# Separate buffer rings for table tiles and gathered rows, and another split of the weighted rows

**Trace summary.** The page is one execution under the profiler, slowest core; times in us unless marked ns, Lnnn a source line. Parts: engine busy times, 40 slices in busy tenths (PEclk is TensorE's granted clock), DMA queues, the critical chain, the costliest instruction groups (busy, mean ns, idle before and its releaser), DMA issues.

```text
span 2433.4 us, 22741 instructions
## 1 busy us (share of the span) xinstructions
PE 2059.8 (85%) x7874; PEld 1331.3 (55%) x7874; DVE 1416.8 (58%) x3213; ACT 549.4 (23%) x1524; POOL 940.6 (39%) x814
## 2 busy tenths in 40 slices
PE   6999999877699988877788799998898888886546
PEld 6777666566566664656576794443574333332212
DVE  0111134355878865789866779755557656445555
ACT  1111024312011111224321572000571111010111
POOL 2000000000335553657541503434373655566776
PEclk9999998789797888976898558999999999998779
DMA  5221333256676787988785706978687999999999
GB/s 155 104 104 69 121 143 138 78 208 216 207 277 210 251 318 267 383 301 286 271 302 208 293 4 209 351 292 330 220 273 258 370 349 365 339 362 390 357 385 345
DMA packets 190626, 614.89 MB, mean 253 GB/s; under 512 B 18096, under 2 KB 18096, under 8 KB 190512
## 3 DMA queue, kind: packets, MB, share of 16 engines
q0 software_dynamic: 111168, 403.64, 46.0%
q1 hardware_dynamic: 76400, 202.92, 22.5%
q10 hardware_dynamic: 2944, 6.89, 0.8%
HBM read 610.22 MB, written 3.15 MB: 252 GB/s over the span
## 4 chain that ended last, share of the span: by engine, by line
PE 60%; DVE 10%; POOL 9%; issue 9%; DMA 9%; ACT 2%; another core or an unknown queue 2%; ACTq 0%; SPq 0%; DVEq 0%; POOLq 0%
PE ps L1659 59%; POOL sb_arena L631 7%; DVE sb_arena L1147 3%; DMA sb_arena<-in_peer_u,sb_idx 2%; POOL sb_wring L631 2%; DMA sb_arena<-in_peer_v 2%; DMA sb_wring<-in_peer_v 1%; DMA sb_wring<-in_w_out 1%; DMA sb_gains<-in_norm_g 1%; DMA sb_wring<-in_peer_u,sb_idx 1%; DMA sb_wring<-in_peer_v,sb_idx 1%; DVE sb_arena L1599 1%; DMA sb_arena<-in_peer_v,sb_idx 1%; DMA sb_wring<-in_w_in 0%
## 5 line engine op out<-in xcount | busy, mean ns | idle before, releaser
L631 POOL DMA_INDIRECT sb_arena<-in_peer_u,sb_idx x405 | 523.1, 1292 | 1153.1 <-DVE sb_idx L1137 617.9
L1659 PE MATMUL ps<-sb_arena 128*128 128x64 f32 (+9 forms) x2576 | 654.0, 414 | 93.7 <-DMA sb_arena<-in_peer_v 39.7
L1659 PEld LDWEIGHTS ps<-sb_arena 128*128 128x128 f32 (+4 forms) x2576 | 437.5, 223 | 301.5 <-issue 211.3
L1659 PE MATMUL ps<-sb_arena,sb_wring 128*128 128x256 f32 (+2 forms) x2816 | 540.7, 354 | 45.7 <-issue 37.9
L1147 DVE CUSTOM_DVE_ANT_0 sb_arena<-sb_arena 128x1024 f32<-128x1024 f32 x405 | 480.8, 1221 | 105.9 <-DMA sb_arena<-in_peer_u,sb_idx 102.1
L1659 PEld LDWEIGHTS ps<-sb_arena,sb_wring 128*128 128x128 f32 x2816 | 473.2, 203 | 101.1 <-issue 44.4
L1659 PE MATMUL ps<-sb_wring,sb_arena 128*128 128x512 f32 (+3 forms) x1072 | 467.1, 594 | 53.3 <-DMA sb_wring<-in_peer_v 21.8
L1659 PEld LDWEIGHTS ps<-sb_wring,sb_arena 128*128 128x128 f32 (+1 forms) x1072 | 207.5, 196 | 301.4 <-issue 231.8
L631 POOL DMA_INDIRECT sb_arena<-in_peer_v,sb_idx x166 | 177.1, 1067 | 139.1 <-DVE sb_coef L1147 73.5
L1659 PE MATMUL ps<-sb_arena,sb_poolw 128*128 128x512 f32 (+1 forms) x388 | 181.8, 605 | 34.4 <-DMA sb_arena<-in_peer_v,sb_idx 28.3
L631 POOL DMA_INDIRECT sb_wring<-in_peer_u,sb_idx x107 | 132.2, 1235 | 113.6 <-PE ps L1659 89.5
(11 more groups left out here) (239 smaller groups left out, 1352.7 us busy)
## 6 DMA issues: line engine op xcount, KB each, us to landing
sb_wring<-in_w_in SPq DMA_DIRECT2D x52, 1024.0 KB, 7.4
sb_arena<-in_peer_v SPq DMA_DIRECT2D x70, 512.0 KB, 12.2
sb_wring<-in_peer_w_q SPq DMA_DIRECT2D x32, 1024.0 KB, 7.4
sb_wring<-in_peer_v SPq DMA_DIRECT2D x58, 512.0 KB, 11.7
sb_wring<-in_w_o SPq DMA_DIRECT2D x16, 1024.0 KB, 7.0
sb_wring<-in_w_out SPq DMA_DIRECT2D x8, 1024.0 KB
sb_arena<-in_peer_u,sb_idx POOLq DMA_INDIRECT x405
sb_arena<-in_x ACTq DMA_DIRECT2D x8, 512.0 KB, 8.0
```

What stands on the lines that cost most here:

```text
L631: nc.gpsimd.indirect_dma_start(gathered[buf(n)], None, table, bass.IndirectOffsetOnAxis(ap=idx[:, t, at_:at_ + 1], axis=0))\
L1659: return nc.tensor.matmul(o, l, r, start=start, stop=stop)
```

**Timings so far.**

| What | us |
|---|---|
| Median of 3 runs | 2436.73 |
| Lowest and highest | 2421.6, 2440.57 |
| The profiled execution's own time | 2435.17 |
| Its span | 2433.4 |
| TensorE busy | 2059.8 (85%) |
| VectorE busy | 1416.8 (58%) |
| GpSimd busy | 940.6 (39%) |

**Reference program.**

```python
best_s, best_pos = lax.top_k(cand_s.reshape(TOKEN_BLOCK, PEER_HEADS, k * k), k)
idx = jnp.take_along_axis(cand_i.reshape(TOKEN_BLOCK, PEER_HEADS, k * k), best_pos, axis=-1)
g = jax.nn.softmax(best_s, axis=-1)
pre = jnp.einsum('td,thkd->thk', xt, u[idx], preferred_element_type=jnp.float32)
coef = (g * jax.nn.gelu(pre, approximate=False)).astype(v.dtype)
return jnp.einsum('thk,thkd->td', coef, v[idx])
```

**Change tried.** The tiles get a ring of six buffers. Gathered rows get a ring of twelve, and sixteen buffers at first, four of them early row buffers (the rank scratch moves away from there). From head 24's `v` rows on, all buffers are one ring again. The `u` rows of heads 16 to 18 go between the first builds, those of head 24 between the second. VectorE adds all 16 `v` rows of heads 18 to 23; heads 24 to 31 stay shared by odd and even rows. TensorE runs the 64 first tiles, the second builds with heads 16 and 17, the 64 last tiles and then the shared heads, with nothing between the tiles. The `acc_done` semaphore is replaced by waits on `d_used` and `v_used`.

```diff
-        rank = cut(layer_end, 2, TG * H * TOPK)
+        rank = cut(after, 2, TG * H * TOPK)
...
-        SEQ = [("u", 16), ("u", 17)]
-        for m in range(18, 23):
-            SEQ += stream(12) + [("u", m)]
-        SEQ += stream(4) + [("b", 0), ("u", 23), ("v", 16), ("v", 17)]
-        for m in range(24, 29):
-            SEQ += [("u", m)] + stream(12) + [("v", m - 6)]
-        SEQ += [("v", 23), ("u", 29)] + stream(4) + [("v", k) for k in range(24, 27)]
-        SEQ += [("u", 30), ("v", 27), ("v", 28), ("u", 31), ("v", 29), ("v", 30), ("v", 31)]
+        FIRST_TILES = [("d", i) for i in range(HALF)]
+        LAST_TILES = [("d", i) for i in range(HALF, NK)]
+        BEFORE = [("u", k) for k in range(16, 24)]
+        BESIDE = [("b", 0), ("u", 24), ("v", 16), ("v", 17)]
+        LATER = [item for k in range(25, 31) for item in (("u", k), ("v", k - 7))]
+        LAST = [("v", 24), ("v", 25), ("v", 26), ("u", 31)] + [("v", k) for k in range(27, CHUNKS)]
+        SEQ = BEFORE + BESIDE + LATER + LAST
+        WITH_FIRST, WITH_SECOND = (16, 17, 18), (24,)
...
-        OPEN = place["d", NK - 1] + 1
+        ROWS = LATE + NK
+        OPEN = place["v", 24]
         def on_vector(k, j):
-            return k not in WITH_BUILD and j % 2 == 1
+            return k not in WITH_BUILD and (n_of(k) < OPEN or j % 2 == 1)
...
-        first_ring = list(KEYS) + list(RING)
-        second_ring = list(OVER) + list(SCORES) + first_ring
+        tile_ring = list(RING)[:-2]
+        row_ring = list(KEYS) + list(RING)[-2:]
+        opening = list(KEYS) + list(range(4)) + list(RING)[-2:]
+        last_ring = list(OVER) + list(SCORES) + tile_ring + row_ring
...
# VectorE
+                first_rows = dots(16)
+                for _ in range(len(KEYS) + 4):
+                    next(first_rows)
+                yield from tops_of(18)
+                third_rows = dots(18)
+                between = chain(first_rows, dots(17), tops_of(19), third_rows)
+                for b in range(BUILDS):
+                    picks(b)
+                    next(between)
+                for _ in between:
+                    pass
...
# TensorE
-            for kind, k in SEQ:
-                if kind == "d":
-                    dense(k)
-                elif kind == "b":
...
+            for i in range(HALF):
+                dense(i)
+            between = [weighted(k_) for k_ in WITH_BUILD]
+            for b in range(BUILDS):
+                build(BUILDS + b)
+                next(between[0 if b < TOPK else 1])
+            for i in range(HALF, NK):
+                dense(i)
+            for kind, k in LAST:
+                if kind == "v":
                     for _ in weighted(k):
                         pass
```

More of the change, by code:

```diff
@@ L1 @@
 from contextlib import ExitStack
+from itertools import chain
 import numpy as np
@@ L200, in build @@
         pick_j = [cut(skT_at + n * PICK * P, PICK, P) for n in range(2)]
-        rank = cut(layer_end, 2, TG * H * TOPK)
-        rank_u = cut(layer_end + 2 * TG * H * TOPK, 2, TG * H * TOPK).bitcast(U32)
+        rank = cut(after, 2, TG * H * TOPK)
+        rank_u = cut(after + 2 * TG * H * TOPK, 2, TG * H * TOPK).bitcast(U32)
         x2r = cut(tb, TG, D)
@@ L252, in build @@
         u_used = sem("u_used"); v_used = sem("v_used"); vector_used = sem("vector_used"); gelu_done = sem("gelu_done")
-        coef_done = sem("coef_done"); diag_done = sem("diag_done"); acc_done = sem("acc_done")
+        coef_done = sem("coef_done"); diag_done = sem("diag_done");
         acc_read = sem("acc_read"); out_sent = sem("out_sent")
@@ L257, in build @@
         d_used = sem("d_used")
-        tile_landed = {b: sem(f"tile{b}") for b in list(KEYS) + list(RING)}
+        tile_landed = {b: sem(f"tile{b}") for b in RING}
         plan, index = [], {}
@@ L467, in build @@
         EARLY = [("u", k) for k in range(EARLY_CHUNKS)]
-        SEQ = [("u", 16), ("u", 17)]
-        tiles = iter(range(NK))
-        def stream(n):
-            return [("d", next(tiles)) for _ in range(n)]
-        for m in range(18, 23):
-            SEQ += stream(12) + [("u", m)]
-        SEQ += stream(4) + [("b", 0), ("u", 23), ("v", 16), ("v", 17)]
-        for m in range(24, 29):
-            SEQ += [("u", m)] + stream(12) + [("v", m - 6)]
-        SEQ += [("v", 23), ("u", 29)] + stream(4) + [("v", k) for k in range(24, 27)]
-        SEQ += [("u", 30), ("v", 27), ("v", 28), ("u", 31), ("v", 29), ("v", 30), ("v", 31)]
+        FIRST_TILES = [("d", i) for i in range(HALF)]
[6 more added lines that the diff above has]
+        WITH_FIRST, WITH_SECOND = (16, 17, 18), (24,)
         WITH_BUILD = (16, 17)
         order_of_dmas, place = [], {}
-        for kind, k in EARLY + SEQ:
+        for kind, k in EARLY + FIRST_TILES + LAST_TILES + SEQ:
             place[kind, k] = len(order_of_dmas)
@@ L488, in build, with n_of @@
         LATE = EARLY_CHUNKS * TOPK
-        OPEN = place["d", NK - 1] + 1
+        ROWS = LATE + NK
+        OPEN = place["v", 24]
         def on_vector(k, j):
-            return k not in WITH_BUILD and j % 2 == 1
+            return k not in WITH_BUILD and (n_of(k) < OPEN or j % 2 == 1)
+        def n_of(k):
+            return place["v", k]
         v_at, taken = {}, {False: 0, True: 0}
@@ L507, in buf @@
                 return n % EARLY_BUFS
+            if n < ROWS:
+                return tile_ring[(n - LATE) % len(tile_ring)]
+            if n < ROWS + len(opening):
+                return opening[n - ROWS]
             if n < OPEN:
-                return first_ring[(n - LATE) % len(first_ring)]
-            return second_ring[(n - OPEN) % len(second_ring)]
+                return row_ring[(n - ROWS - len(opening)) % len(row_ring)]
+            return last_ring[(n - OPEN) % len(last_ring)]
         uses, count_of, had, seen = {}, {}, {}, {}
@@ L556, in _ @@
             table = a["peer_v_2"][0]
-            for n in range(LATE, GATHERS):
-                kind, i, _ = order_of_dmas[n]
-                if kind == "d":
-                    wait_buffer(sp, n)
-                    sp.dma_start(gathered[buf(n)], table[i * P:(i + 1) * P, :]).then_inc(tile_landed[buf(n)], 16)
+            for n in range(LATE, ROWS):
+                i = n - LATE
+                wait_buffer(sp, n)
+                sp.dma_start(gathered[buf(n)], table[i * P:(i + 1) * P, :]).then_inc(tile_landed[buf(n)], 16)
             sp.wait_ge(x2_sent, 16 * TG)
@@ L1041, in _ @@
                 elif kind == "v" and m not in WITH_BUILD:
-                    if m == CHUNKS - LAG:
+                    if m == LAST[LAST.index(("u", CHUNKS - 1)) + 1][1]:
                         exp_soft(CHUNKS - 1)
@@ L1179, in finish @@
             def finish(t):
-                dve.wait_ge(acc_done, t + 1)
                 if t < TG:
+                    dve.wait_ge(d_used, NK)
                     dve.wait_ge(x2_back, 16 * TG)
+                else:
+                    dve.wait_ge(v_used, sum(not on_vector(k, j) for k in range(EARLY_CHUNKS, H * t + H)
+                                            for j in range(TOPK)))
                 mine = sum(on_vector(k, j) for k in range(EARLY_CHUNKS, H * t + H) for j in range(TOPK))
@@ L1210, in experts @@
                     yield
-                k_top, k_w = 2 * H + 3, 2 * H
+                k_top, k_w = 2 * H + 4, 2 * H
+                first_rows = dots(16)
[9 more added lines that the diff above has]
+                    pass
                 for kind, k in SEQ:
                     if kind == "u":
[L1214 to L1229, removed]
+                        if k not in WITH_FIRST + WITH_SECOND:
+                            for _ in range(3):
+                                if k_top < CHUNKS and k_top < k + 5:
+                                    yield from tops_of(k_top)
+                                    k_top += 1
                             yield from dots(k)
@@ L1234, in experts @@
                     elif kind == "b":
-                        rows_ = dots(23)
+                        between = chain(*[dots(k_) for k_ in WITH_SECOND])
                         for b in range(BUILDS):
                             picks(BUILDS + b)
-                            if b < TOPK:
-                                next(rows_)
+                            for _ in range(2):
+                                next(between, None)
                     elif kind == "v" and k not in WITH_BUILD:
@@ L2118, in dense @@
                 last.then_inc(d_used, 1)
-                if i == NK - 1:
-                    pe.wait_ge(d_used, NK)
-                    pe.sem_inc(acc_done, TG)
             def weighted(k):
@@ L2139, in weighted @@
                     last.then_inc(v_used, 1)
-                    if row == last_row:
-                        pe.wait_ge(v_used, m + 1)
-                        pe.sem_inc(acc_done, 1)
                     yield
```

**After the run.** Run time went down by 3.1%.

| | us |
|---|---|
| Before, median (lowest to highest) | 2435.61 (2421.6 to 2440.57) |
| After, median (lowest to highest) | 2356.57 (2350.95 to 2365.94) |
| Ratio after to before, 95% interval | 0.9688 (0.9637 to 0.974) |
| Span of the profiled execution, before and after | 2433.4 and 2353.0 |

The account below looks back on a forecast made before the run. The prediction took transfers to bound the kernel from the second dense half on: a start near 1836 us plus 539 us for 382 transfers gives 2375 us, and 20 us for finish and unfilled stretches gives 2395 us, range 2350 to 2440.

Parts of the forecast that it names:

- Bytes and not TensorE bound the second dense half: From the second dense half on, transfers bind; moving 48 rows removes about 100 us of overlapped matmuls, worth little of itself.
- The count of what is left at the second dense half: At the start of the second dense half, 58 tiles and 324 row sets remain: 382 transfers of 1.41 us.
- Where the extra transfers come from: In the first builds, where transfer engines stand idle at half clock, about 12 more transfers fit.
- When the second dense half begins: After the second builds, the second dense half starts near 1836 us, with six tiles and twelve rows ready.
- The term for the first tiles: The first 64 tiles run at 3.46 us each, 221 us in all, with fewer waits for tiles.
- That for the second builds with late `v` rows: Before the second builds, late v rows cost 8.5 us two or three times, about 23 us; the builds about 104 us.
- The rest: From the second dense half's start, 539 us of transfers to 2375 us, plus 20 us for finish and unfilled stretches.
- How long the last tiles and VectorE's rows take: Beside the second tiles, VectorE needs about 290 us for rows and top-ks, transfers about 335 us.
- Transfers to the very end: From the second dense half's start to the kernel's end, transfers and not TensorE bind, 96% busy at 372 GB/s before.
- The way to end slower, twelve buffers that starve the transfers: Beside the tiles, twelve in-order buffers leave transfers a fifth idle: about 70 us more, 2465 us; slower by over 1%: 0.14.

**Why the prediction was right in kind and short in size.**

The forecast was 2395 us, 41 us of gain, and 2356.6 us were measured, 79 us of gain: inside the range of 2350 to 2440 us, but near its lower end. Against the profiled span of 2353.0 us the miss is 42 us: 22 us up to the start of the second dense half and 20 us behind it. The main cause of the measured 79 us is the ring. Before, tiles and gathered rows took turns in one ring of buffers, so a gather had to wait until TensorE was done with a tile, and the transfers ran at 298 GB/s while the first 64 tiles were multiplied and at 355 GB/s behind the second builds. With nothing changed but the rings (of their own for tiles and rows, one again from the `v` rows of head 24 on, and, for one head, two of VectorE's dots to a second build in place of one), the kernel took 2377.9 us, a ratio of 0.9753 (0.9701 to 0.9804), which is 58 of the 79 us. The rates were then 363 and 386 GB/s, and 49 us of that gain lie behind the second builds. The other 21 us are about what the rows of one more head, loaded ahead of the second dense half, are worth; no run has that alone.

- **Bytes and not TensorE bound the second dense half: held.** The prediction said so, and that 48 row sets fewer on TensorE were worth little of themselves. With the old split put back in the changed kernel TensorE worked 71 us more beside the last tiles, and the kernel took 2352.1 us, 0.9677 (0.9631 to 0.9723): no loss. The split alone, in the kernel before, was worth 26 us (2406.3 us, 0.9916 (0.9886 to 0.9947)). There, with one ring, TensorE's rows also kept buffers from the transfers: beside the last tiles GpSimd's waits for TensorE fell from 49.9 to 15.6 us.
- **The count of what is left at the second dense half: held.** 382 transfers were forecast. Measured were 388 GB/s x 219.9 us, 368 x 114.7 and 374 x 204.7, together 204.1 MB, which is 389 transfers of 524 KB, a few of them no tiles and no rows.
- **Where the extra transfers come from: mis-sized, and the larger part was left out.** The prediction put "about 12 more transfers" into the first builds. In the changed kernel's profile these moved 18.3 against 16.8 MB, but more had been loaded ahead of them; in the run with the old split, which has the same first part and whose first builds end when those of the kernel before do, it was 185 GB/s x 112.5 us = 20.8 MB, eight transfers more. Rows gained and tiles lost, as six tile buffers hold fewer tiles than the one ring did. More of the extra came with the first tiles, 81.8 MB in 221.8 us against 72.1 MB in 242.0 us, 18 transfers, because the gathers no longer waited for tiles. With the first builds as before, the changed kernel took 2369.4 us, 13 us more, though the two intervals meet.
- **When the second dense half begins: mis-sized.** Forecast was 1836 us, measured 1813.7 us. The term for the first tiles was good (221 us, measured 221.8). That for the second builds with late `v` rows (23 + 104 us, measured 129.4) fits by luck: TensorE worked 116.5 us there and waited 12.9 us for two rows. The 104 us were the length of a piece of the chain that left TensorE at 1824.5 us, while the builds went on to 1834.0 us; the prediction also took 1849 us, the end of a wait for tiles, for the start of the second dense half before the change. The forecast was late by 12 us in the first builds (they were to end 6 us later, and ended 6 us earlier, by the luck of that execution) and by some 13 us that its terms do not give: 1468.5 + 6 + 221 + 23 + 104 are 1822.5 us.
- **The rest: mis-sized.** 539 us and 20 us more for stretches that do not keep the transfers full were forecast; it took 539.3 us in all, 379 GB/s on average. The prediction carried the old rate of 372 GB/s over and added waits to it. The rings took waits away instead, and beside the tiles the rate was 388 GB/s. How long the last tiles and VectorE's rows take was forecast well, as about 335 us set by the transfers; measured were 334.6 us.
- **Transfers to the very end: held only in part.** With half of each of the last 64 tiles left unloaded, 16.8 MB less, the time fell by 17 us and not by the 44 us that bytes alone would give. Behind the last tiles, while TensorE waits, GpSimd's issue of the gathers fills the time: 92.24 us for 74 gathers and 0.30 us of pause at each make 114.4 of 114.7 us, at 368 GB/s.
- **The way to end slower, twelve buffers that starve the transfers: did not come.** Beside the last tiles the transfer engines were busy 99% of the time.

The Trainium skill, "DMA: Bandwidth & Descriptors", section Bandwidth, gives 425 GB/s for a GpSimd-issued transfer of 16 MB with one core at work. The trace agrees in kind: windows of 25 us reach 409 or 410 GB/s here, somewhat less, and the mean beside the last tiles is 388.

**What to carry to other kernels.**

In a ring each transfer waits for the last user of the buffer it is given, so two kinds of data with different consumers in one ring make each loader wait for the other's consumer; look for a loader that waits for an engine that never reads its data. Where transfers bound a stage, sum the bytes that are left at a point and divide by the rate of a saturated window, and look for time far ahead of it in which the transfer engines stand idle. Work taken off an engine that only overlaps the transfers buys nothing of itself, though it may when it also frees buffers, as the split alone did here.

**What the runs showed of the hardware.**

An indirect gather's issue on GpSimd is not of a fixed length: in the changed kernel it took from 0.93 to 2.00 us. The 44 issues during which VectorE did nothing took 0.93 or 0.94 us, and where VectorE ran dots without a pause the issues could keep step with them. GpSimd in such a stretch (start us, us, engine, line, operation):

```profile
2058.22 1.97 POOL L638 DMA_INDIRECT sb_wring<-in_peer_u,sb_idx  x1 [0.31 <-issue]
2060.49 1.99 POOL L638 DMA_INDIRECT sb_arena<-in_peer_u,sb_idx  x1 [0.30 <-issue]
2062.79 1.98 POOL L638 DMA_INDIRECT sb_arena<-in_peer_u,sb_idx  x1 [0.30 <-issue]
...
2069.66 0.98 POOL L638 DMA_INDIRECT sb_arena<-in_peer_v,sb_idx  x1 [0.30 <-issue]
2070.95 0.98 POOL L638 DMA_INDIRECT sb_arena<-in_peer_v,sb_idx  x1 [0.31 <-issue]
```

VectorE at that time:

```profile
2058.16 1.22 DVE L1154 CUSTOM_DVE_ANT_0 sb_arena<-sb_arena 128x1024 f32<-128x1024 f32 x1
...
2059.30 1.22 DVE L1154 CUSTOM_DVE_ANT_0 sb_arena<-sb_arena 128x1024 f32<-128x1024 f32 x1
...
2060.45 1.22 DVE L1154 CUSTOM_DVE_ANT_0 sb_arena<-sb_arena 128x1024 f32<-128x1024 f32 x1
...
2069.88 1.23 DVE L1154 CUSTOM_DVE_ANT_0 sb_wring<-sb_wring,sb_arena 128x1024 f32<-128x1024 f32 x1
...
2071.16 1.22 DVE L1154 CUSTOM_DVE_ANT_0 sb_arena<-sb_arena 128x1024 f32<-128x1024 f32 x1
```

At first dots start 1.15 us apart and gathers 2.3 us apart, one to two dots. Ten microseconds later both are 1.28 us apart, but for another reason: now VectorE waits for rows. Each of these dots starts 0.02 us after its row has landed, and the rows land 1.28 us apart, which is 410 GB/s, the pace of saturated transfers. Between two dots VectorE then pauses for 0.13 us, and an issue takes 0.98 us. That dots without a pause lengthen the issue is argued from this and was not tested by a run of its own; that gathers slow VectorE is not shown. The Trainium skill, "SBUF — State Buffer", section "SBUF: two separate sides", has VectorE and GpSimd share one port pair as an exclusive lock, which a VectorE operation with two SBUF inputs holds against a GpSimd operation that reads SBUF. The dot has two such inputs and the gather reads its indices there, so for the dots the trace agrees in kind. The scaled addition has two such inputs too, and four issues that lay wholly within one took 0.93 or 0.94 us, so there the trace shows no lock.

At 2.3 us for 524 KB the gathers are issued at 228 GB/s. That does not slow the transfers at once, as they still have gathers issued before: the time from issue to landing fell from 15.2 us (issued at 2036.8 us) to 6.6 us (at 2069.7 us), and only then the rate. While the issues were long, and later (stretches as above; the busy share is a sum of packet times and can come out just above 1):

```profile
2056.00:2069.60 13.60, 0.00 (x0) 0.00 (x0) 13.55 (x22) 0.00 (x0) 11.53 (x7) 0.50 1.03 410
...
2100.00:2120.00 20.00, 0.00 (x0) 0.00 (x0) 15.71 (x27) 0.00 (x0) 16.34 (x13) 0.50 0.88 305
```

So VectorE's dots may make GpSimd the limit of a stage that would be bound by transfers.
